# Stick-breaking attention with the queries on the partitions: a scan on VectorE in place of triangle products on TensorE

**Trace summary.** The page is one execution under the profiler, slowest core; times in us unless marked ns, Lnnn a source line. Parts: engine busy times, 40 slices in busy tenths (PEclk is TensorE's granted clock), DMA queues, the critical chain, the costliest instruction groups (busy, mean ns, idle before and its releaser), DMA issues.

```text
span 1953.3 us, 27683 instructions
## 1 busy us (share of the span) xinstructions
PE 1937.4 (99%) x9214; PEld 1607.0 (82%) x9214; DVE 1141.6 (58%) x2151; ACT 835.8 (43%) x1635; POOL 111.3 (6%) x170
## 2 busy tenths in 40 slices
PE   8999999999999999999999999999999999999999
PEld 6788788888888888888888888888888888888887
DVE  5655577887777865734555464645454545456332
ACT  5643344444444434533444353535353535354211
POOL 1100010111110110010000000000000000000010
PEclk9999999999999999999999999999999999999999
DMA  9522221322322312344422222222222222223341
GB/s 356 217 107 86 76 76 69 93 75 77 95 72 68 97 65 97 110 149 141 144 97 93 86 91 86 86 91 70 107 70 93 79 91 86 92 86 119 130 160 65
DMA packets 33402, 202.50 MB, mean 104 GB/s; under 512 B 4528, under 2 KB 4656, under 8 KB 12624
## 3 DMA queue, kind: packets, MB, share of 16 engines
q1 hardware_dynamic: 23616, 166.73, 23.8%
q0 software_dynamic: 9600, 35.10, 6.5%
q10 hardware_dynamic: 144, 0.10, 0.0%
HBM read 193.50 MB, written 8.42 MB: 103 GB/s over the span
## 4 chain that ended last, share of the span: by engine, by line
PE 94%; DMA 3%; DVE 2%; ACT 1%; issue 0%; SPq 0%; POOL 0%; DVEq 0%; ACTq 0%
PE gemm L1376 81%; PE pb L1376 11%; PE pb L1379 2%; DMA raw<-in_w 1%; DMA scratch<-in_rows_in 1%; DVE w_lo L738 0%; DVE act_lo L747 0%; DMA scratch<-in_memT 0%; ACT w_hi L352 0%; ACT scratch L401 0%; DVE act_lo L760 0%; DVE scratch L932 0%; DVE w_lo L757 0%; ACT act_hi L411 0%; ACT scratch L423 0%
## 5 line engine op out<-in xcount | busy, mean ns | idle before, releaser
L1376 PE MATMUL gemm<-act_lo,w_hi 128*128 128x512 f32 x2512 | 976.1, 391 | 6.7 <-DVE act_lo L760 3.3
L1376 PE MATMUL gemm<-act_hi,w_hi 128*128 128x512 f32 x2384 | 953.4, 400 | 1.3 <-DVE act_lo L769 1.1
L1376 PE MATMUL gemm<-act_hi,w_lo 128*128 128x512 f32 x2368 | 924.5, 390 | 0.0
L1376 PEld LDWEIGHTS gemm<-act_lo,w_hi 128*128 128x128 f32 x2512 | 473.4, 188 | 100.7 <-issue 9.5
L1376 PEld LDWEIGHTS gemm<-act_hi,w_hi 128*128 128x128 f32 x2384 | 448.3, 188 | 92.1 <-issue 7.2
L1376 PEld LDWEIGHTS gemm<-act_hi,w_lo 128*128 128x128 f32 x2368 | 444.4, 188 | 95.7
L352 ACT ACTIVATE w_hi<-raw 128x512 fp32r<-128x512 f32 x620 | 339.1, 618 | 410.3 <-PE gemm L1376 394.1
L738 DVE TENSOR_TENSOR w_lo<-raw,w_hi 128x512 fp32r<-128x512 f32 x620 | 396.5, 696 | 141.0 <-ACT w_hi L352 139.2
L1376 PEld LDWEIGHTS pb<-scratch 128*128 128x128 f32 (+1 forms) x892 | 128.7, 190 | 29.0 <-DVE scratch L1091 6.0
L1376 PE MATMUL pb<-scratch 128*128 128x128 f32 (+4 forms) x892 | 136.6, 279 | 2.0 <-DVE scratch L753 1.7
L1234 DVE SCALAR_TENSOR_TENSOR scratch<-gemm,scratch 128x512 f32<-128x512 f32 x24 | 16.6, 692 | 150.1 <-PE gemm L1376 149.8
(11 more groups left out here) (242 smaller groups left out, 1492.6 us busy)
## 6 DMA issues: line engine op xcount, KB each, us to landing
raw<-in_w SPq DMA_DIRECT2D x156, 1024.0 KB, 4.8
scratch<-in_rows_in POOLq DMA_DIRECT2D x6, 1024.0 KB, 9.1
big<-in_xT POOLq DMA_DIRECT2D x4, 1024.0 KB, 14.1
scratch<-rows POOLq DMA_DIRECT2D x16, 256.0 KB, 6.3
scratch<-in_xT POOLq DMA_DIRECT2D x16, 256.0 KB, 3.1
x<-big POOLq DMA_DIRECT2D x16, 256.0 KB, 2.3
scratch<-x POOLq DMA_DIRECT2D x16, 256.0 KB, 4.0
outT<-scratch POOLq DMA_DIRECT2D x16, 256.0 KB, 3.6
```

Source lines behind the costliest of these rows:

```text
L1376: return nc.tensor.matmul(out, a, b, start=start, stop=stop, skip_group_check=skip)
```

**Starting point.**

| what | value |
|---|---|
| median of 3 runs | 1953.34 us (1953.31 to 1953.82) |
| profiled execution, its own time | 1954.91 us |
| its span in the profile | 1953.3 us |
| TensorE matmul busy | 1937.4 us, 99% |
| VectorE busy | 1141.6 us, 58% |
| ScalarE busy | 835.8 us, 43% |
| granted TensorE clock, mean | 0.999 |

**Computes.**

```python
def stick_breaking_attention(q, k, v):
    """A[t,s] = beta_ts * prod_{s<j<t} (1 - beta_tj), s < t."""
    ...
        z = jnp.einsum('bhtd,bhsd->bhts', qb, kb).astype(jnp.float32) * scale
        ...
        causal = s_idx < t_idx
        log_stay = jnp.where(causal, jax.nn.log_sigmoid(-z), 0.0)
        after = lax.cumsum(log_stay, axis=3, reverse=True) - log_stay
        w = jnp.where(causal, jnp.exp(jax.nn.log_sigmoid(z) + after), 0.0)
        outs.append(jnp.einsum('bhts,bhsd->bhtd', w.astype(v.dtype), vb))

def second_block(x, ...):
    ...
    ya = stick_breaking_attention(qa, ka, va)
    yb = chunk_band_attention(qb, kb, vb, ...)
    mixed = concatenate([ya * silu(ga), yb * silu(gb)])
    x = x + mixed @ w_out
```

**Patch.** The scores are now computed with the queries on the partitions. The sum over the later keys of one query is then along the free axis, and one scan on VectorE makes it, read and written from the end; a subtraction takes it from the scores. There is no split of the softplus into high and low parts, and no partial sums over blocks. After the exponential the weights lie the wrong way for `values`, so TensorE turns them by ten transposes into PSUM, from where ScalarE and VectorE split them. The masks are turned as well. The place in the stream (step 11 of unit 4) is the same under a new name.

```diff
@@ -655,26 +649,21 @@
                         act.wait_ge(sem["evac"], u + (j + 1))
                         A([QH, KH][j], [QA, KA][j], ACT.Copy).then_inc(sem["a_hi"], 1)
 
-                for b in range(NB):
-                    lb = LB[:, UP[b]:UP[b] + UN[b]]
-                    act.wait_ge(sem["a_z"], NB * h + b + 1)
-                    st.then(A(lb, pb[b][:, 0:UN[b]], ACT.Abs))
+                for i, c in enumerate(reversed(range(NB))):
+                    lb = LB[:, DO[c]:DO[c] + DNN[c]]
+                    act.wait_ge(sem["a_z"], NB * h + i + 1)
+                    st.then(A(lb, pb[c][:, 0:DNN[c]], ACT.Abs))
                     st.then(A(lb, lb, ACT.Exp, scale=-1.0))
                     A(lb, lb, ACT.Ln, bias=1.0).then_inc(sem["a_l"], 1)
                 next_hi(3)
-                act.wait_ge(sem["a_sp"], NB * (h + 1))
-                A(SPHI, SPB, ACT.Copy).then_inc(sem["a_sph"], 1)
-                act.wait_ge(sem["a_rest"], 3 * h + 3)
-                A(RHI, REST, ACT.Copy).then_inc(sem["a_sph"], 1)
-                for i, b in enumerate(reversed(range(NB))):
-                    wb = WB[:, UP[b]:UP[b] + UN[b]]
-                    act.wait_ge(sem["a_diag"], NB * h + i + 1)
-                    ins = A(wb[:, 0:P], wb[:, 0:P], ACT.Exp)
-                    if UN[b] > P:
-                        ins = A(wb[:, P:], pb[b][:, P:UN[b]], ACT.Exp)
-                    st.then(ins)
-                    A(WBH[:, UP[b]:UP[b] + UN[b]], wb, ACT.Copy).then_inc(sem["a_w"], 1)
+                for i, c in enumerate(reversed(range(NB))):
+                    wb = WB[:, DO[c]:DO[c] + DNN[c]]
+                    act.wait_ge(sem["a_x"], NB * h + i + 1)
+                    A(wb, wb, ACT.Exp).then_inc(sem["a_w"], 1)
                 sigmoid("g_y", 2 * h + 1, "g_sig")
+                for b in range(NB):
+                    act.wait_ge(sem["a_tp"], NB * h + b + 1)
+                    A(WBH[:, UP[b]:UP[b] + UN[b]], pb[b][:, 0:UN[b]], ACT.Copy).then_inc(sem["a_wh"], 1)
 
                 for j in range(2):
                     act.wait_ge(sem["evac"], u + (5 + j))
...
@@ -1241,34 +1230,22 @@
                 st.then(V.tensor_copy(VTH, pb[4][:, :]))
                 V.tensor_tensor(VTL, pb[4][:, :], VTH.bitcast(F32), ALU.subtract).then_inc(sem["a_vtok"], 1)
 
-                for b in range(NB):
-                    spb = SPB[:, UP[b]:UP[b] + UN[b]]
-                    dve.wait_ge(sem["a_l"], NB * h + b + 1)
-                    st.then(V.scalar_tensor_tensor(spb, pb[b][:, 0:UN[b]], 0.0, LB[:, UP[b]:UP[b] + UN[b]], ALU.max, ALU.add))
-                    V.tensor_tensor(spb[:, 0:P], spb[:, 0:P], C["strict"], ALU.mult).then_inc(sem["a_sp"], 1)
-                dve.wait_ge(sem["a_sp"], NB * (h + 1))
-                V.tensor_copy(REST[:, 0:P], SPB[:, UP[2]:UP[2] + P])
-                V.tensor_tensor(REST[:, P:2 * P], SPB[:, UP[2] + P:UP[2] + 2 * P], SPB[:, UP[3]:UP[3] + P], ALU.add)\
-                    .then_inc(sem["a_rest"], 1)
-                V.tensor_copy(REST[:, 2 * P:3 * P], SPB[:, UP[1]:UP[1] + P]).then_inc(sem["a_rest"], 1)
-                dve.wait_ge(sem["a_rest"], 3 * h + 2)
-                V.tensor_tensor(REST[:, 3 * P:5 * P], SPB[:, UP[1] + P:UP[1] + 3 * P], REST[:, 0:2 * P], ALU.add)\
-                    .then_inc(sem["a_rest"], 1)
+                for i, c in enumerate(reversed(range(NB))):
+                    t = slice(DO[c], DO[c] + DNN[c])
+                    own = slice(DO[c] + DNN[c] - P, DO[c] + DNN[c])
+                    dve.wait_ge(sem["a_l"], NB * h + i + 1)
+                    st.then(V.scalar_tensor_tensor(SPB[:, t], pb[c][:, 0:DNN[c]], 0.0, LB[:, t], ALU.max, ALU.add))
+                    st.then(V.tensor_tensor(SPB[:, own], SPB[:, own], C["strict"], ALU.mult))
+                    sp = SPB[:, t][:, ::-1]
+                    st.then(V.tensor_tensor_scan(LB[:, t][:, ::-1], sp, sp, 0.0, ALU.add, ALU.max))
+                    st.then(V.tensor_tensor(WB[:, t], pb[c][:, 0:DNN[c]], LB[:, t], ALU.subtract))
+                    V.scalar_tensor_tensor(WB[:, own], WB[:, own], 0.0, C["hide"], ALU.min, ALU.add).then_inc(sem["a_x"], 1)
                 gate_in(3, SGA)
                 next_lo(3)
-                dve.wait_ge(sem["a_sph"], 2 * h + 1)
-                V.tensor_tensor(SPLO, SPB, SPHI.bitcast(F32), ALU.subtract)
-                dve.wait_ge(sem["a_sph"], 2 * h + 2)
-                dve.wait_ge(sem["a_rest"], 3 * h + 3)
-                V.tensor_tensor(RLO, REST, RHI.bitcast(F32), ALU.subtract).then_inc(sem["a_spl"], 1)
-                for i, b in enumerate(reversed(range(NB))):
-                    dve.wait_ge(sem["a_cum"], NB * h + i + 1)
-                    V.scalar_tensor_tensor(WB[:, UP[b]:UP[b] + P], pb[b][:, 0:P], 0.0, C["hide"], ALU.min, ALU.add)\
-                        .then_inc(sem["a_diag"], 1)
-                for i, b in enumerate(reversed(range(NB))):
+                for b in range(NB):
                     t = slice(UP[b], UP[b] + UN[b])
-                    dve.wait_ge(sem["a_w"], NB * h + i + 1)
-                    V.tensor_tensor(WBL[:, t], WB[:, t], WBH[:, t].bitcast(F32), ALU.subtract).then_inc(sem["a_wl"], 1)
+                    dve.wait_ge(sem["a_wh"], NB * h + b + 1)
+                    V.tensor_tensor(WBL[:, t], pb[b][:, 0:UN[b]], WBH[:, t].bitcast(F32), ALU.subtract).then_inc(sem["a_wl"], 1)
                 gate_silu(2 * h + 1, SGA)
                 for j in range(2):
                     unit(u + 4 + j)
...
@@ -1727,26 +1704,17 @@
                 ins.then_inc(sem["a_vps"], 1)
 
                 pe.wait_ge(sem["a_lo"], 2 * h + 2)
+                for c in reversed(range(NB)):
+                    mm3(pb[c][:, 0:DNN[c]], (QH, QL), (KH, KL), c, slice(0, DNN[c])).then_inc(sem["a_z"], 1)
+                d2(3, 2)
+                d2(4, 0, TURN_AT)
+
+                pe.wait_ge(sem["a_w"], NB * h + NB)
                 for b in range(NB):
-                    mm3(pb[b][:, 0:UN[b]], (KH, KL), (QH, QL), b, slice(b * P, S)).then_inc(sem["a_z"], 1)
-                d2(3, 2)
-                d2(4, 0, CUM_AT)
-
-                pe.wait_ge(sem["a_spl"], h + 1)
-                for b in reversed(range(NB)):
-                    own = slice(UP[b], UP[b] + UN[b])
-                    mm(pb[b][:, 0:UN[b]], sums[:, 0:P], SPHI[:, own], False, False, skip=True)
-                    ins = mm(pb[b][:, 0:UN[b]], sums[:, 0:P], SPLO[:, own], False, b == NB - 1, skip=True)
-                    if b < NB - 1:
-                        if b == NB - 2:
-                            later = SPHI[:, UP[b + 1]:UP[b + 1] + P], SPLO[:, UP[b + 1]:UP[b + 1] + P]
-                        else:
-                            t = slice(RO[b + 1], RO[b + 1] + RN[b + 1])
-                            later = RHI[:, t], RLO[:, t]
-                        mm(pb[b][:, P:UN[b]], sums[:, P:2 * P], later[0], False, False, skip=True)
-                        ins = mm(pb[b][:, P:UN[b]], sums[:, P:2 * P], later[1], False, True, skip=True)
-                    ins.then_inc(sem["a_cum"], 1)
-                d2(4, CUM_AT)
+                    for c in range(b, NB):
+                        ins = tp(pb[b][:, (c - b) * P:(c - b + 1) * P], WB[:, DO[c] + b * P:DO[c] + (b + 1) * P])
+                    ins.then_inc(sem["a_tp"], 1)
+                d2(4, TURN_AT)
                 d2(5, 0, 2)
                 pe.wait_ge(sem["a_wl"], NB * h + NB)
                 pe.wait_ge(sem["a_vtok"], h + 1)
...
@@ -1803,7 +1771,7 @@
 
     j, i = np.meshgrid(np.arange(P), np.arange(P), indexing="ij")
     m = {"ident": i == j, "ones": i >= 0, "tri_from": i >= j, "tri_to": i <= j,
-         "strict": i > j, "hide": np.where(i > j, 0.0, NEG)}
+         "strict": i < j, "hide": np.where(i < j, 0.0, NEG)}
     for k in range(LEVELS):
         m[f"level{k}"] = (i >> k) ^ (j >> k) == 1
     return np.concatenate([m[n].astype(np.float32) for n in CONSTS], axis=1)
```

More of the change, by code:

```diff
@@ L42 @@
 M1 = XA + DN
-CUM_AT = 11
+TURN_AT = 11
 CONSTS = ["ident", "ones", "tri_from", "tri_to", "strict", "hide"] + [f"level{k}" for k in range(7)]
@@ L101, in build @@
         w_hi_t, w_lo_t = sb("w_hi_t", [P, 3 * S], F32R), sb("w_lo_t", [P, 3 * S], F32R)
-        sb("below_r", [P, 3 * S])
-        rest_t = sb("rest_t", [P, 3 * S], F32R)
-        sb("below_v", [P, 3 * S])
+        sb("below_v", [P, 9 * S])
         vtok_t = sb("vtok_t", [P, 2 * S], F32R)
@@ L145, in build @@
         n = NB * (NB + 1) // 2 * P
-        SPHI, SPLO = parts[:, 0:n], parts[:, n:2 * n]
         QH, QL, KH, KL, SQH = (parts[:, i * S:(i + 1) * S] for i in range(5))
@@ L152, in build @@
         VTH, VTL = vtok_t[:, 0:S], vtok_t[:, S:2 * S]
[L153 to L156, removed]
+        WBH, WBL, PTH, PTL = w_hi_t[:, 0:n], w_lo_t[:, 0:n], parts[:, 0:n], parts[:, n:2 * n]
         ACC1, ACC2, R1, R12, XIN, X2, OUTS = tl(4), tl(5), tl(27), tl(26), tl(6, 2), tl(8), tl(10, 2)
@@ L222, in build @@
             slot_in0 slot_in1 o1_sq o1_acc o1_st o1_ss o1_r1 o1_t o1_r2 o1_r12
```

(6 more changed lines are left out.)

**Forecast.** TensorE was taken to bound the kernel (94% of the chain that ended last); 2.07 us removed less 1.05 us added saves 1.02 us a head, 8.2 us over eight heads, giving 1945.2 us, range 1943.5 to 1949.5.

**Outcome.** Change in run time: -0.38%.

The changed kernel takes 1946.21 us (median of 7 runs, 1945.53 to 1947.07) against 1953.66 us before (7 runs, 1952.71 to 1954.10): 7.45 us less. The ratio is 0.9962, 95% interval 0.9952 to 0.9973, so it is faster by 0.27% to 0.48%. The time predicted was 1945.2 us.

A forecast was written before the change was run, and what follows sets the result against it.

The forecast's parts named there:

- The sum: TensorE's stream per head: 2.07 us of triangle and ones products removed, 1.05 us of transposes added, balance 1.02 us.
- the allowance of 0.05 us: TensorE, per head: 0.05 us added for the restart, on top of 1.00 us for the ten transposes.
- No wait of TensorE: At the turn: weights ready near 1026.5 us, about 3 us before TensorE comes at about 1029.4 us.
- half pace: VectorE's chain, if the scan goes at half a plain operation's pace: 10.3 us instead of 8.3, ending near 1024 us.
- The copies after the turn: Copies following the transposes were said to stand where the old copies stood, with no wait expected.
- The other side: VectorE scan six times slower than plain, TensorE waits about 2.6 us a head, about 1966 us; chance of slower 0.07.

**Why the prediction was right.**

**The main cause.** TensorE is the chain that ended last (94% of it, before and after), and the change took work out of its stream: fourteen products with a triangle and a block of minus ones, 2.07 us a head, gave way to ten transposes, 1.01 us a head. A head takes 98.87 us instead of 99.83, which makes 7.7 us over eight heads; the medians differ by 7.45 us. Both prices were shown on their own: with the fourteen products sent twice the old kernel took 16.8 us longer (8 x 2.07 = 16.6), and with the ten transposes sent three times the new one took 17.4 us longer (8 x 2.19 = 17.5).

**The sum.** The prediction set 2.07 us removed against 1.05 us added, 1.02 us a head. The trace shows 0.96 us. The term that was a little off is the allowance of 0.05 us for what the transposes cost beyond their own 1.00 us. The 21 projection matmuls from the turn to the values product take 4.90 us, where 21 of the usual distance of 0.227 us are 4.77 us: 0.13 us extra, the first of them alone 0.08 us (0.31 us to the next start). After the old sums the same 21 took 4.80 us. So 2.10 us were removed and 1.14 us added, counted with what follows them. Nothing else in the head changed its time: without the stretch from the scores to `values` it is 73.9 us in both kernels (second head: 99.83 - 25.90 before, 98.87 - 24.94 after).

**No wait of TensorE.** The prediction put the weights about 3 us ahead of TensorE; they were 3.6 us ahead (ready at 1024.81 us, the turn at 1028.39 us). It reckoned 10.3 us for VectorE's chain with a scan at half pace, and the trace has 9.8 us (1012.33 to 1022.16 us). Two misses partly cancel in this: the four scans of a head take 3.30 us where half pace was priced at 4.0 us, and some 0.3 us of pauses between the operations were left out. VectorE's groups by shape in the changed kernel (busy us, mean ns):

```profile
L1240 DVE TENSOR_TENSOR_SCAN scratch<-scratch 128x512 f32<-128x512 f32 x8 | 9.8, 1224 | 0.3
...
L1241 DVE TENSOR_TENSOR scratch<-pb,scratch 128x512 f32<-128x512 f32 x8 | 5.5, 692 | 0.3
...
L1240 DVE TENSOR_TENSOR_SCAN scratch<-scratch 128x128 f32<-128x128 f32 x8 | 3.4, 424 | 0.3
...
L1241 DVE TENSOR_TENSOR scratch<-pb,scratch 128x128 f32<-128x128 f32 x8 | 2.3, 292 | 0.3
```

A scan of 512 columns takes 1.22 us and one of 128 columns 0.42 us, 2.08 ns a column; the plain subtraction takes 0.69 and 0.29 us, 1.04 ns a column. The Trainium skill, "DVE: opcode table, instruction layouts, handler registers and perf-mode slots", section on datapath and trigger behaviour, says that the built-in scan runs at half throughput; the trace agrees with these two numbers. The room is real: with every scan done twice the kernel took 1946.53 us, against 1946.21 us without. VectorE's room is even larger than the 3.6 us by which the weights are early, because ScalarE converts projection weights (2.20 us from 1021.17 us) before it comes to the exponentials: with the scans doubled VectorE's chain ended 3.4 us later, and the weights were still 2.5 us early, so the room is about 5.9 us a head.

**The copies after the turn.** These split the turned weights into high and low parts, and they were held to fall where the old copies fell, without a wait. Their last low part ends 3.0 us before TensorE needs it (1031.34 against 1034.30 us). In the kernel before the last one was:

```profile
1033.85 0.69 DVE L1271 TENSOR_TENSOR w_lo_t<-scratch,w_hi_t 128x512 fp32r<-128x512 f32 x1 [0.68 <-ACT w_hi_t L676]
```

It ended 1.7 us before TensorE needed it (1034.54 against 1036.25 us). From the first of the sums to that end it was 5.16 us, and from the first transpose it is now 2.95 us: the sums held 1.06 us more of the stream, and the masks and exponentials lay in this path, where they now lie ahead of the turn.

**The other side.** The feared case was a scan six times slower than a plain operation, with TensorE waiting 2.6 us a head and 1966 us in all. The scan is 1.7 times as long as a plain operation in this kernel (3.30 us for the four widths against 1.96). When the chain was made too long on purpose, by doing each scan five times, TensorE did stand still for 7.9 us a head, and the kernel took 2027.68 us. In that single run another 2.3 us a head went to the slow clock behind the wait (a granted clock of 0.50), a term that neither the feared case nor the expectation of that run had. Whether a wait of 2.6 us would bring it too, no run shows.

**What to carry to other kernels.**

Where one engine is the chain from end to end, price a change by what it takes from that engine's stream, read as the distance from the first start of a group to the start of what follows; the durations of pipelined matmuls overlap and say something else (a 128-column transpose lasts 0.27 us and holds the stream for 0.10). Work may then be moved to a less busy engine even in a slower form, as long as it ends before the busy one comes for it: here VectorE's room is about 5.9 us a head, so one extra scan per block (3.3 us a head) is free, and four (13.2 us) are not. And count the room as a cliff: with the four extra scans, the standstill of 7.9 us a head was followed by a stretch at half the clock, which cost 2.3 us more.

**What was not expected of the hardware.**

With each scan done five times, TensorE stood still for 7.9 us a head. In the first head its granted clock was 0.50 (1.2 of 2.4 GHz) for the 3.5 us behind the standstill, and ten transposes took 2.05 us instead of 1.01; the clock had been 1.00 while the matmuls followed one another. The Trainium skill, "TensorE: Matmul & The Clock Gate", Part 1, describes a gate that sets one of these two levels by how busy TensorE has been, and the trace agrees with both levels.

Transposes cost little back to back: with the turn sent three times, thirty in a row start 0.107 us apart, at a granted clock of 1.00 from the first to the last, though each is recorded with 272 ns on average. The Trainium skill, "TensorE: Matmul & The Clock Gate", Part 4, gives about 275 ns for a 128x128 bf16 transpose within a kernel; the float32 transposes of this trace come close to that duration, and the stream pays 0.10 to 0.11 us for each.
